# A hybrid decoder trunk on eight cores: the A and Z products of the RWKV doubling loop as one wide matmul per head

**Profile.** How to read it: one execution, slowest core, us unless ns; L and a number is a source line. 1 busy time by engine, 2 the same in 40 slices (tenths; PEclk the granted TensorE clock), 3 DMA queues, 4 the chain that set the end, 5 groups by cost and what they waited for, 6 DMA issues and landing times.

```text
span 8116.5 us, 72658 instructions; the slowest of 8 cores (8056.3 to 8116.5 us)
## 1 busy us (share of the span) xinstructions
PE 4302.1 (53%) x28774; PEld 3618.2 (45%) x28774; DVE 3672.3 (45%) x6347; ACT 1540.4 (19%) x3057; POOL 75.3 (1%) x123
## 2 busy tenths in 40 slices
PE   0845455454646464554551464646464646465555
PEld 0844444443535454443441454545454545454444
DVE  0055362626353544535342545454545454545543
ACT  0021211212121212211110212121212121212220
POOL 0000000000000000000000000000000000000000
PEclk9975757575767666665755676767666767666665
DMA  7510607060514223240633131313131313131244
GB/s 112 147 45 24 140 1 163 0 151 11 125 29 108 45 79 75 56 97 19 161 82 102 29 92 41 91 42 91 42 90 43 89 45 90 43 83 50 54 121 96
DMA packets 990210, 609.49 MB, mean 75 GB/s; under 512 B 48645, under 2 KB 973623, under 8 KB 987694
## 3 DMA queue, kind: packets, MB, share of 16 engines
q1 hardware_dynamic: 977822, 509.19, 24.0%
q0 software_dynamic: 12048, 95.65, 6.7%
HBM read 637.38 MB, written 91.18 MB: 90 GB/s over the span
## 4 chain that ended last, share of the span: by engine, by line
PE 41%; DVE 31%; DMA 17%; ACT 8%; issue 2%; SPq 1%; DVEq 0%; POOLq 0%; ACTq 0%
PE psb L289 38%; DVE scr L316 21%; DMA wbuf<-wb_mlp_w 7%; ACT scr L312 4%; DVE scrR L316 4%; PE psb L294 3%; ACT scrR L312 2%; DMA scr<-xp 2%; DVE scr L342 2%; DMA wbuf<-wb_w_in 2%; ACT L312 2%; DMA Dcol<-ssd_d 1%; DMA scr<-wb_ada_w 1%; DVE scr L332 1%; DVE scr L369 1%
## 5 line engine op out<-in xcount | busy, mean ns | idle before, releaser
L289 PE MATMUL psb<-scr,wbuf 128*128 128x256 bf16 (+3 forms) x14256 | 1721.4, 286 | 520.5 <-DVE scr L316 238.6
L289 PEld LDWEIGHTS psb<-scr,wbuf 128*128 128x128 bf16 (+1 forms) x14256 | 1382.6, 108 | 842.5 <-DVE scr L316 205.4
L316 DVE TENSOR_TENSOR scr<-scr 64x512 f32<-64x512 f32 (+12 forms) x1613 | 914.8, 575 | 729.8 <-ACT scr L312 708.1
L312 ACT ACTIVATE scr<-psb 128x256 f32<-128x256 f32 (+6 forms) x1475 | 612.2, 415 | 2541.0 <-PE psb L289 1716.4
L289 PE MATMUL psb<-scr 128*128 128x128 f32 (+3 forms) x5168 | 646.4, 296 | 250.3 <-DVE scr L316 198.8
L294 PE MATMUL psb<-cblob_sb,scr 128*128 128x128 f32 (+11 forms) x1544 | 287.3, 358 | 895.7 <-DVE scr L316 490.1
L289 PEld LDWEIGHTS psb<-scr 128*128 128x128 f32 (+2 forms) x5168 | 609.3, 204 | 284.4 <-DVE scr L316 178.1
L294 PEld LDWEIGHTS psb<-cblob_sb,scr 128*128 128x128 f32 (+11 forms) x1544 | 227.3, 193 | 946.9 <-DVE scr L316 511.7
L312 ACT ACTIVATE scrR<-scr 128x256 fp32r<-128x256 f32 (+4 forms) x147 | 149.5, 1017 | 2066.5 <-DVE scr L342 1433.5
L289 PE MATMUL psb<-scrR,cbr 128*128 128x256 f32 (+6 forms) x698 | 227.4, 458 | 581.1 <-DVE scrR L316 336.7
L289 PE MATMUL psb<-scrR 64*128 64x128 f32 (+5 forms) x2052 | 433.9, 362 | 62.7 <-DVE scrR L316 30.7
(11 more groups left out here) (151 smaller groups left out, 3921.2 us busy)
## 6 DMA issues: line engine op xcount, KB each, us to landing
wbuf<-wb_mlp_w SPq DMA_DIRECT2D x576, 512.0 KB
wbuf<-wb_w_in SPq DMA_DIRECT2D x198, 512.0 KB
wb_mlp_w<-mlp_w POOLq DMA_DIRECT2D x32, 1024.0 KB, 11.9
scr<-ada_w SPq DMA_DIRECT2D x24, 1024.0 KB
wbuf<-wb_w_out SPq DMA_DIRECT2D x72, 256.0 KB
wb_ada_w<-ada_w POOLq DMA_DIRECT2D x8, 1536.0 KB, 16.1
scr<-wb_ada_w SPq DMA_DIRECT2D x24, 512.0 KB
wb_w_in<-w_in POOLq DMA_DIRECT2D x8, 1412.0 KB, 14.7
```

The lines of the kernel that those rows point to most:

```text
L289: return self.op("tensor", lambda e: e.matmul(o, a, b, start=start, stop=stop), reads=[lhsT, rhs], writes=[out])
L312: return self.op("scalar", lambda e: e.activation(out=o, in_=a, func=func, **kw), reads=rd, writes=[out])
L316: return self.op(eng, lambda e: e.tensor_tensor(out=o, in0=a, in1=b, op=op), reads=[in0, in1], writes=[out])
```

**Timings so far.**

- time, median of 2 runs: 8126.17 us (8099.37 to 8152.97)
- the profiled execution's own time: 8118.07 us
- its span (slowest core): 8116.5 us
- spans of the cores: 8056.3 to 8116.5 us
- mean granted TensorE clock: 0.663 to 0.673
- TensorE busy: 4302.1 us (53%), 28774 matmul records
- VectorE busy: 3672.3 us (45%)
- ScalarE busy: 1540.4 us (19%)
- chain that ended last: PE 41%, DVE 31%, DMA 17%, ACT 8%

**Task.**

```python
def _rwkv_step(S, inp):
    r_t, w_t, k_t, v_t, a_t, b_t = inp
    sa = jnp.einsum('bhvk,bhk->bhv', S, a_t)
    S = S * w_t[:, :, None, :] + sa[..., None] * b_t[:, :, None, :] + v_t[..., None] * k_t[:, :, None, :]
    return S, jnp.einsum('bhvk,bhk->bhv', S, r_t)
...
s_last, o = lax.scan(_rwkv_step, st_rwkv.astype(f32), (r, decay, k, v, -kk, kk * a))   # 4 heads of 64, SEQ = 2048
```

**Modification.** The A and Z of a head lie side by side in one buffer (`AZ`, 256 columns per head). From the second product on, one matmul of 256 columns per head makes the next A and the Z product together, into two PSUM banks of two heads each; the B product follows. The banks are evicted half by half: A by ScalarE, Z by an add on VectorE. The number of DMA semaphores per queue goes from 16 to 8.

```diff
-    NDMASEM = 16
+    NDMASEM = 8
...
+        W2 = 2 * Tc
+        AZ = [scr.alloc(4 * W2), scr.alloc(4 * W2)]
...
+        def Apart(buf, h0=0, nh=4):
+            return buf(v3(buf.a(0, Tc, 0, 4 * W2), 4)[:, h0:h0 + nh, 0:Tc])
+
+        def Zpart(buf, h0=0, nh=4):
+            return buf(v3(buf.a(0, Tc, 0, 4 * W2), 4)[:, h0:h0 + nh, Tc:W2])
+
+        def Ah(buf, h):
+            return buf.f(0, Tc, h * W2, h * W2 + Tc)
...
+        p.tt(Zpart(AZ[1]), Apart(AZ[0]), bc_mid(ident[0:Tc, 0:Tc], 1, 4), ALU.add, eng="gpsimd")
         nst = 7 if kind == "P" else 2
-        zi = 0
-        for i in range(1, nst):
-            Ao, Bo, An, Bn = As[(i - 1) % 2], Bs[(i - 1) % 2], As[i % 2], Bs[i % 2]
-            psB = p.bank()
+
+        def Bh(j, h):
+            return Bs[j % 2].f(0, Tc, h * Tc, (h + 1) * Tc)
+
+        psB = p.bank()
+        for h in range(4):
+            p.mm(psB[0:Tc, h * Tc:(h + 1) * Tc], Ah(AZ[0], h), Bh(0, h))
+        if 1 <= nst - 2:
+            psA = p.bank()
             for h in range(4):
-                p.mm(psB[0:Tc, h * Tc:(h + 1) * Tc], Ao.f(0, Tc, h * Tc, (h + 1) * Tc), Bo.f(0, Tc, h * Tc, (h + 1) * Tc))
-            if i < nst - 1:
-                psA = p.bank()
+                p.mm(psA[0:Tc, h * Tc:(h + 1) * Tc], Bh(0, h), Ah(AZ[0], h))
+        p.copy(Bs[1].f(0, Tc, 0, W4), psB[0:Tc, 0:W4])
+        if 1 <= nst - 2:
+            p.act(Apart(AZ[1]), v3(psA[0:Tc, 0:W4], 4), AF.Copy)
+        for j in range(1, nst):
+            cur, nxt = AZ[j % 2], AZ[(j + 1) % 2]
+            if j < nst - 1:
+                psF = [p.bank(), p.bank()]
                 for h in range(4):
-                    p.mm(psA[0:Tc, h * Tc:(h + 1) * Tc], Bo.f(0, Tc, h * Tc, (h + 1) * Tc), Ao.f(0, Tc, h * Tc, (h + 1) * Tc))
-            p.copy(Bn.f(0, Tc, 0, W4), psB[0:Tc, 0:W4])
-            if i < nst - 1:
-                p.act(An.f(0, Tc, 0, W4), psA[0:Tc, 0:W4], AF.Copy)
-            psZ = p.bank()
-            for h in range(4):
-                p.mm(psZ[0:Tc, h * Tc:(h + 1) * Tc], Bn.f(0, Tc, h * Tc, (h + 1) * Tc), Zs[zi].f(0, Tc, h * Tc, (h + 1) * Tc))
-            p.tt(Zs[1 - zi].f(0, Tc, 0, W4), Zs[zi].f(0, Tc, 0, W4), psZ[0:Tc, 0:W4], ALU.add)
-            zi = 1 - zi
-        Z = Zs[zi]
+                    p.mm(psF[h // 2][0:Tc, (h % 2) * W2:(h % 2 + 1) * W2], Bh(j, h), cur.f(0, Tc, h * W2, (h + 1) * W2))
+                psB = p.bank()
+                for h in range(4):
+                    p.mm(psB[0:Tc, h * Tc:(h + 1) * Tc], Ah(cur, h), Bh(j, h))
+                p.copy(Bs[(j + 1) % 2].f(0, Tc, 0, W4), psB[0:Tc, 0:W4])
+                for hf in range(2):
+                    pv = v3(psF[hf][0:Tc, 0:2 * W2], 2)
+                    if j + 1 <= nst - 2:
+                        p.act(Apart(nxt, 2 * hf, 2), pv[:, :, 0:Tc], AF.Copy)
+                    p.tt(Zpart(nxt, 2 * hf, 2), Zpart(cur, 2 * hf, 2), pv[:, :, Tc:W2], ALU.add)
+            else:
+                psZ = p.bank()
+                for h in range(4):
+                    p.mm(psZ[0:Tc, h * Tc:(h + 1) * Tc], Bh(j, h), Zh(cur, h))
+                p.tt(Zpart(nxt), Zpart(cur), v3(psZ[0:Tc, 0:W4], 4), ALU.add)
```

More of the change, by code:

```diff
@@ L1527, in amat, with Zh @@
             p.tt(R(dv) if rnd else dv, v3(ps[0:Tc, 0:W4], 4), bc_mid(mask[0:Tc, 0:Tc], 1, 4), ALU.mult)
-        A0, B0 = [scr.alloc(W4) for _ in range(2)]
+        W2 = 2 * Tc
+        AZ = [scr.alloc(4 * W2), scr.alloc(4 * W2)]
+        B0 = scr.alloc(W4)
         AakT, ArkT, ArbT = [scrR.alloc(W4) for _ in range(3)]
-        amat(bt, at, strict, A0, rnd=False)
+        def Apart(buf, h0=0, nh=4):
[4 more added lines that the diff above has]
+            return buf.f(0, Tc, h * W2, h * W2 + Tc)
+        def Zh(buf, h):
+            return buf.f(0, Tc, h * W2 + Tc, (h + 1) * W2)
+        ps = p.bank()
+        for h in range(4):
+            p.mm(ps[0:Tc, h * Tc:(h + 1) * Tc], bt.f(0, 64, h * Tc, (h + 1) * Tc), at.f(0, 64, h * Tc, (h + 1) * Tc), r=True)
+        p.tt(Apart(AZ[0]), v3(ps[0:Tc, 0:W4], 4), bc_mid(strict[0:Tc, 0:Tc], 1, 4), ALU.mult)
         amat(at, bt, strictT, B0, rnd=False)
@@ L1535, in rwkv_chunk @@
         amat(bt, rt, incl, ArbT)
-        Zs = [scr.alloc(W4), scr.alloc(W4)]
-        As = [A0, scr.alloc(W4)]
         Bs = [B0, scr.alloc(W4)]
-        p.tt(Zs[0](v3(Zs[0].a(0, Tc, 0, W4), 4)), A0(v3(A0.a(0, Tc, 0, W4), 4)), bc_mid(ident[0:Tc, 0:Tc], 1, 4), ALU.add, eng="gpsimd")
+        p.tt(Zpart(AZ[1]), Apart(AZ[0]), bc_mid(ident[0:Tc, 0:Tc], 1, 4), ALU.add, eng="gpsimd")
         nst = 7 if kind == "P" else 2
-        zi = 0
-        for i in range(1, nst):
-            Ao, Bo, An, Bn = As[(i - 1) % 2], Bs[(i - 1) % 2], As[i % 2], Bs[i % 2]
-            psB = p.bank()
-            for h in range(4):
-                p.mm(psB[0:Tc, h * Tc:(h + 1) * Tc], Ao.f(0, Tc, h * Tc, (h + 1) * Tc), Bo.f(0, Tc, h * Tc, (h + 1) * Tc))
-            if i < nst - 1:
-                psA = p.bank()
-                for h in range(4):
-                    p.mm(psA[0:Tc, h * Tc:(h + 1) * Tc], Bo.f(0, Tc, h * Tc, (h + 1) * Tc), Ao.f(0, Tc, h * Tc, (h + 1) * Tc))
-            p.copy(Bn.f(0, Tc, 0, W4), psB[0:Tc, 0:W4])
-            if i < nst - 1:
-                p.act(An.f(0, Tc, 0, W4), psA[0:Tc, 0:W4], AF.Copy)
-            psZ = p.bank()
-            for h in range(4):
-                p.mm(psZ[0:Tc, h * Tc:(h + 1) * Tc], Bn.f(0, Tc, h * Tc, (h + 1) * Tc), Zs[zi].f(0, Tc, h * Tc, (h + 1) * Tc))
-            p.tt(Zs[1 - zi].f(0, Tc, 0, W4), Zs[zi].f(0, Tc, 0, W4), psZ[0:Tc, 0:W4], ALU.add)
-            zi = 1 - zi
@@ L1560, in rwkv_chunk @@
+        AZfin = AZ[nst % 2]
         if kind == "P":
@@ L1609, in rwkv_chunk @@
         for h in range(4):
-            p.mm(psU[0:Tc, h * 64:(h + 1) * 64], Z.f(0, Tc, h * Tc, (h + 1) * Tc), Ysb.f(0, Tc, h * 64, (h + 1) * 64))
+            p.mm(psU[0:Tc, h * 64:(h + 1) * 64], Zh(AZfin, h), Ysb.f(0, Tc, h * 64, (h + 1) * 64))
         p.copy(R(Usb.f(0, Tc)), psU[0:Tc, 0:256])
```

**Outcome.** Change in run time: +6.2%.

The changed kernel takes 8628.71 us (median of 11 runs, 8605.79 to 8647.95), against 8129.38 us for the kernel before in the same comparison (10 runs): ratio 1.0624, 95% interval 1.0598 to 1.0649, 499 us slower. The profiled execution took 8647.95 us, with a span of 8646.0 us on the slowest core.

The account below looks back on a forecast made before the run. The prediction took TensorE to set the doubling loop's pace; new waits and a lower clock would add between +275 and +720 us over 32 chunks, taken as +560 us, giving 8690 us, range 8400 to 8930.

Parts of the forecast that it names:

- TensorE idles 2.3 us in each of five steps: Doubling loop: the next wide product waits for B, A and Z, through four serial evictions plus 0.35 us of handovers.
- The four evictions: Doubling step: copy of B, Z add half 0, ACT half 1, Z add half 1, at 0.69, 0.42, 0.38, 0.42 us.
- the serial chain: Each doubling step: evictions run one after another because both halves of A and Z name the whole AZ buffer.
- A step's TensorE work: Products of one doubling step at full clock: taken as 2.4 us, against 2.84 us before the change.
- columns set a record's time: Doubling loop's f32 products: if so, a step keeps nearly 2.8 us of TensorE work.
- the weight load does: Doubling loop's f32 products: if the weight load sets a record's time, a step's TensorE work falls to about 1.9 us.
- I expect it mostly to stay at the half level: Granted clock in the doubling loop: with a hole in each step, mostly half, making a step 7.1 us.
- A chunk's loop: One chunk's doubling loop: 42 us at half clock or 28 us at full clock, in place of 19.4 us.
- may cost some microseconds: DMA at the layer constants: half as many semaphores may cost some microseconds.
- +560 us: Whole kernel: the chosen slowdown, between the full-clock and half-clock cases and nearer the cold one.
- +275 us (full clock): Doubling loop over 32 chunks: the slowdown if the clock is full, 28 us a chunk.
- +720 us (half clock): Doubling loop over 32 chunks: the slowdown at half clock, 42 us a chunk in place of 19.4.

**Why the direction and the size were forecast, and which terms were off.**

The main cause: each doubling step now ends in a serial chain of evictions that TensorE has to wait for, and the gaps also cost it the clock. Before, TensorE ran the loop's f32 products without a gap: the copy of B, the A eviction and the Z add lay under products that did not need them. After, the next wide product needs B, A and Z together.

Idle time ahead of the loop's products rose by 302 us (25.1 to 327.0), of 526 us that the loop lost. The last A, which nobody reads, is about 30 us (an estimate: four products of 0.236 us, 32 chunks). The other 194 us are put down to the granted clock, by subtraction. Most of them can be counted: the 128 runs of products behind a gap of 1.98 us took 4.14 us on average, where one at the full clock took 2.88 us, 160 us in all. Most of the remaining 34 us lies at the loop's start, where the clock is low before the change too: the first run of products of a chunk was below the full clock in all 32 chunks and the second in 17, which cost about 25 us more than the low clock at the loop's start did before (an estimate from the lengths of these runs and 0.118 us a record).

That the gaps cost the clock was tested: products put into the gap that nobody uses took the clock back to 1.00, from the third run of products of every chunk on, and the kernel from 8629 to 8461 us, though they added work and left the chain of evictions as it was.

- "TensorE idles 2.3 us in each of five steps": right in kind; 1.98 us measured before four of the steps, and 1.57 us before the loop's last products. The four evictions were priced at 1.91 us, rightly; the handovers between them were put at 0.35 us and came to 0.07 us.
- The prediction put the serial chain down to the buffer names, by which both halves of A and Z carry the name of the whole buffer. That is right, and half of the story. With A and Z named by their own blocks, and nothing else changed, the gap was 1.11 us and the kernel 8365 us; with the B products ahead of the wide ones alone, 0.99 us and 8345 us. With both, the gap after the first step was gone and the kernel took 8170 us. The forecast did not price the order of the products, which puts the copy of B behind everything.
- A step's TensorE work was put at 2.4 us, halfway between "columns set a record's time" and "the weight load does". That term was mis-sized: at the full clock the work is 2.88 us, as before (2.84), so columns set it. With the wide products split in two and all else kept, the busy time was 832.5 us against 845.4 and the idle time 327.1 against 327.0. Fusing saved next to no TensorE time; even with nearly all waits gone a step took 2.91 us against 2.84.
- "I expect it mostly to stay at the half level", of the granted clock: half right. It neither stayed half nor full but changed between the two levels inside the loop: of the 128 runs of products behind a gap of 1.98 us, 100 had a mean of 0.59 to 0.67 and 28 had 1.00. A step at the half level was forecast at 7.1 us; the step shown, at 0.63, took 6.54. A chunk's loop was forecast at 42 us with the half clock and 28 us with the full one, and took 33.8 to 39.6 us, 35.7 on average, in the 32 chunks.
- Fewer DMA semaphores "may cost some microseconds": nothing was seen; with sixteen again the ratio was 1.0630 against 1.0624.

The mechanism was forecast, the closeness of the number is in part luck. The forecast of +560 us came out at +499. It was a point chosen between +275 us (full clock) and +720 us (half clock), and no row of the kernel before could say where between them the clock would lie. Two errors also partly cancelled (estimates over five steps in each of 32 chunks): waits 0.3 to 0.7 us too long, about 65 us, and TensorE work 0.5 us too short, about 80 us at the full clock and twice that at the half.

The Trainium skill, TensorE: Matmul & The Clock Gate, section "HAM oscillation — how this bites in real kernels", tells of a kernel whose bursts of about 2 us of matmuls are parted by DMA waits of about 3 to 5 us, and whose clock falls again for every burst. This trace shows the same alternation, but with gaps of 1.98 us, shorter than those, and with evictions in place of DMA: 0.63 over the products behind the gap shown, and 1.00 where the gap was filled. The same page, section "Loop structure matters more than you think", says of a loop whose next matmuls follow immediately that a copy out of PSUM does not break TensorE's warmth. That held before the change (1.00 once the loop's first microseconds were over) and not after it, where the next matmuls wait for the evictions.

**What to carry to other kernels.**

Before fusing matmuls, ask what sets the time of the narrow one. Here it was the columns (0.118 us a record from start to start with 128 f32 columns at the full clock, about double that with 256), so the wider matmul had nothing to save. Fusing products that become ready at different times makes the next step wait for the last of them; in a loop that TensorE fills without a gap, issue first the product whose result is needed first, and check that the dependence tracker names parts of a fused buffer separately. Price a gap twice: the gap itself (here 302 us), and the clock of the products behind it (here 160 us).

**What the runs showed of the hardware.**

- The granted clock is at its worst where it matters. With gaps of 1.98 us between runs of products, it was 0.97 on average in the gaps (0.81 to 1.00), and 0.59 to 0.67 over 100 of the 128 runs of products behind them, 1.00 over the other 28. With gaps of 0.99 us it was 1.00 from the third run of products of each chunk on, and with gaps of 1.11 us too in 28 of 32 chunks (0.81 in four). Useless products in the gaps of 1.98 us made the kernel 168 us faster.
- The clock level did not show in the averages: the mean over the span was 0.663 to 0.673 before and 0.665 to 0.670 after. Over the loop of the chunk shown it fell from 0.87 to 0.74.
- For f32 products on a 128x128 operand, the busy time of 1280 records of 256 columns and 2048 of 128 was within 2% of that of 4608 records of 128 columns (845.4 and 832.5 us), at the same total of columns.
